# Residual additions of chunks 1 to 7 on GpSimd between sublayers, with the sum of squares four chunks behind

**Profiler page.** The page is one execution under the profiler, slowest core; times in us unless marked ns, Lnnn a source line. Parts: engine busy times, 40 slices in busy tenths (PEclk is TensorE's granted clock), DMA queues, the critical chain, the costliest instruction groups (busy, mean ns, idle before and its releaser), DMA issues.

```text
span 1389.6 us, 24055 instructions
## 1 busy us (share of the span) xinstructions
PE 1266.4 (91%) x9033; PEld 1202.5 (87%) x9033; DVE 936.1 (67%) x1555; ACT 655.4 (47%) x1100; POOL 290.0 (21%) x214
## 2 busy tenths in 40 slices
PE   5999999999367899999989999999966689999998
PEld 4999999889255899999989999987964479999998
DVE  3766644779996676664476665466999957766543
ACT  3544444444365654444455444454335475544432
POOL 3000000546461610000020000035564425000000
PEclk9999999999757999999999999999985599999998
DMA  5454555523200435454535455553340023545451
GB/s 173 141 184 159 164 173 164 161 92 125 87 0 1 161 122 181 151 165 156 165 119 184 154 171 164 164 190 122 106 138 1 0 70 123 173 160 180 144 167 58
DMA packets 179540, 184.63 MB, mean 133 GB/s; under 512 B 6627, under 2 KB 174827, under 8 KB 179470
## 3 DMA queue, kind: packets, MB, share of 16 engines
q1 hardware_dynamic: 178030, 181.93, 40.6%
q0 software_dynamic: 1056, 1.62, 0.5%
q10 hardware_dynamic: 384, 0.13, 0.0%
HBM read 179.73 MB, written 3.93 MB: 132 GB/s over the span
## 4 chain that ended last, share of the span: by engine, by line
PE 68%; DVE 25%; ACT 3%; issue 3%; DMA 0%; DVEq 0%; SPq 0%; ACTq 0%
PE ps L1110 21%; PE ps L1112 20%; PE ps L1111 20%; DVE yc L950 6%; DVE score L866 2%; DVE acc L736 2%; DVE m L864 2%; DVE x L757 2%; DVE hl L722 2%; DVE upd L749 1%; DVE prob L981 1%; DVE prob L969 1%; DVE ropb L839 1%; PE ps L1340 1%; DVE proj L843 1%
## 5 line engine op out<-in xcount | busy, mean ns | idle before, releaser
L1110 PE MATMUL ps<-hh,wlo 128*128 128x288 f32 x1920 | 575.8, 300 | 19.2 <-DVE hl L722 10.1
L1111 PE MATMUL ps<-hl,whi 128*128 128x288 f32 x1920 | 567.6, 296 | 0.0
L1112 PE MATMUL ps<-hh,whi 128*128 128x288 f32 x1920 | 565.8, 295 | 0.0
L712 DVE TENSOR_TENSOR wlo<-raw,whi 128x1024 fp32r<-128x1024 f32 (+1 forms) x269 | 320.5, 1193 | 287.0 <-ACT whi L403 283.7
L403 ACT ACTIVATE whi<-raw 128x1024 fp32r<-128x1024 f32 (+1 forms) x336 | 347.4, 1035 | 236.5 <-PE ps L1112 213.2
L1110 PEld LDWEIGHTS ps<-hh,wlo 128*128 128x128 f32 x1920 | 361.2, 188 | 27.5 <-issue 14.2
L1112 PEld LDWEIGHTS ps<-hh,whi 128*128 128x128 f32 x1920 | 362.7, 189 | 0.0
L1111 PEld LDWEIGHTS ps<-hl,whi 128*128 128x128 f32 x1920 | 361.9, 188 | 0.6
L1050 POOL TENSOR_TENSOR wlo<-raw,whi 128x1024 fp32r<-128x1024 f32 x67 | 166.3, 2499 | 492.1 <-ACT whi L403 492.0
L1110 PE MATMUL ps<-ghi,wlo 128*128 128x288 f32 x704 | 208.4, 296 | 0.0
L1111 PE MATMUL ps<-glo,whi 128*128 128x288 f32 x704 | 207.7, 295 | 0.0
(11 more groups left out here) (202 smaller groups left out, 1186.5 us busy)
## 6 DMA issues: line engine op xcount, KB each, us to landing
raw<-in_ffn_w_up SPq DMA_DIRECT2D x88, 1024.0 KB, 5.1
raw<-in_ffn_w_down SPq DMA_DIRECT2D x32, 1024.0 KB, 5.1
raw<-in_w_in SPq DMA_DIRECT2D x24, 1024.0 KB, 5.2
raw<-in_ffn_w_down SPq DMA_DIRECT2D x16, 768.0 KB, 4.5
raw<-in_w_out SPq DMA_DIRECT2D x8, 1024.0 KB, 5.1
kc<-in_cache_k SPq DMA_DIRECT2D x2, 1024.0 KB, 8.1
vc<-in_cache_v SPq DMA_DIRECT2D x2, 1024.0 KB, 8.3
xrow<-in_x_prompt SPq DMA_DIRECT2D x1, 1024.0 KB, 5.4
```

Source lines behind the costliest of these rows:

```text
L712: dve.tensor_tensor(wlo[:, split_slot, 0:n, :], raw[:, raw_slot, 0:n, cols], whi[:, split_slot, 0:n, :].bitcast(F32), ALU.subtract).then_i ...
L1110: pe.matmul(out, wlo[:, slot, k, :], hi, start=start, stop=False)
L1111: pe.matmul(out, whi[:, slot, k, :], lo, start=False, stop=False)
L1112: return pe.matmul(out, whi[:, slot, k, :], hi, start=False, stop=stop)
```

**Old kernel.**

| what | value |
|---|---|
| median of 3 runs | 1393.87 us (1392.57 to 1399.64) |
| span of the profiled execution | 1389.6 us |
| own time of the profiled execution | not listed apart from its span |
| TensorE matmul busy | 1266.4 us, 91% |
| VectorE busy | 936.1 us, 67% |
| ScalarE busy | 655.4 us, 47% |
| GpSimd busy | 290.0 us, 21% |
| mean granted clock of TensorE | 0.941 of full speed |

**Computes.**

```python
def rms_norm(x, g):
    xf = x.astype(jnp.float32)
    y = xf * lax.rsqrt(jnp.mean(xf * xf, axis=-1, keepdims=True) + EPS)
    return (y * g.astype(jnp.float32)).astype(x.dtype)

def half_step_ffn(x, g_pre, g_post, w_up, w_down):
    h = rms_norm(x, g_pre) @ w_up
    gate, up = h[..., :D_FF], h[..., D_FF:]
    y = (jax.nn.silu(gate) * up) @ w_down
    return x + 0.5 * rms_norm(y, g_post)

def encoder_layer(x, pos, past, lw):
    x = half_step_ffn(x, lw['ffn1_norm_pre'], lw['ffn1_norm_post'], lw['ffn1_w_up'], lw['ffn1_w_down'])
    h = rms_norm(x, lw['mix_norm_pre'])
    m, new_state = hybrid_mixer(h, pos, past, ...)
    x = x + rms_norm(m, lw['mix_norm_post'])
    x = half_step_ffn(x, lw['ffn2_norm_pre'], lw['ffn2_norm_post'], lw['ffn2_w_up'], lw['ffn2_w_down'])
    return x, new_state
```

**Patch.** At the five boundaries VectorE adds only chunk 0 to the residual; GpSimd adds chunks 1 to 7 (`add_x`). The squares have four buffers in place of two, and GpSimd adds the square of chunk c - 4 to `accx` after the addition of chunk c, and the last four squares at the end. VectorE scales chunks 1 and 2 ahead of the first low half, and chunk c + 3 behind the low half of chunk c. A semaphore of its own, `gained_ready`, counts the scaled chunks. The two new buffers lie where `ysq` lies too. The last residual of the kernel, which no sublayer follows, stays on VectorE.

```diff
--- before.py
+++ after.py
@@ -116,8 +116,12 @@
         y = sb("y", [P, KD * T])
         cinv = sb("cinv", [P, CO])
         accx = sb("accx", [P, T])
-        sq = sb("sq", [P, 2, T])
+        sq_at = at[0]
+        sq = sb("sq", [P, 4, T])
+        sq_end = at[0]
+        at[0] = sq_at + 2 * T * 4
         ysq = sb("ysq", [P, 2 * T])
+        assert at[0] == sq_end
         acc = sb("acc", [P, T])
         root = sb("root", [P, T])
         rinv = sb("rinv", [P, T])
@@ -235,6 +239,7 @@
         y_saved = sem("y_saved")
         acc_ready = sem("acc_ready")
         rcol_ready = sem("rcol_ready")
+        gained_ready = sem("gained_ready")
         rb_done = sem("rb_done")
         ss_done = sem("ss_done")
         proj_saved = sem("proj_saved")
@@ -413,9 +418,9 @@
                 for c in range(KD):
                     act.wait_ge(x_ready, 8 * s + c + 1)
                     act.activation(hh[:, c, :], x[:, c, :], ACT.Copy, scale=par[:, g + c:g + c + 1]).then_inc(hh_ready, 1)
-                    if c >= 2:
-                        act.wait_ge(accx_ready, 10 * s + c + 1)
-                    act.activation(sq[:, c % 2, :], x[:, c, :], ACT.Square).then_inc(sq_ready, 1)
+                    if c >= 4:
+                        act.wait_ge(accx_ready, 10 * s + c - 1)
+                    act.activation(sq[:, c % 4, :], x[:, c, :], ACT.Square).then_inc(sq_ready, 1)
 
             def pre_root(s):
                 act.wait_ge(sx_done, s + 1)
@@ -673,9 +678,9 @@
             for rel in range(4):
                 split_quad(0, 0, rel, old=False)
             for c in range(KD):
-                if c >= 2:
-                    act.wait_ge(accx_ready, c + 1)
-                act.activation(sq[:, c % 2, :], x[:, c, :], ACT.Square).then_inc(sq_ready, 1)
+                if c >= 4:
+                    act.wait_ge(accx_ready, c - 1)
+                act.activation(sq[:, c % 4, :], x[:, c, :], ACT.Square).then_inc(sq_ready, 1)
 
             act.wait_ge(taps_T, 1)
             act.activation(taps[:], bank(1, n=DEPTH * CT * TAPS), ACT.Copy).then_inc(par_ready, 1)
@@ -741,19 +746,16 @@
                 dve.reciprocal(rcol[:], rcol[:]).then_inc(rcol_ready, 1)
                 dve.wait_ge(y_saved, 8 * s + 8)
                 dve.wait_ge(rb_done, s + 1)
-                chain = {}
 
                 def gained(c):
                     if c >= 2:
                         dve.wait_ge(x_ready, 8 * (s + 1) + c - 1)
                     dve.scalar_tensor_tensor(out=upd[:, (c % 2) * T:(c % 2 + 1) * T], in0=y[:, c * T:(c + 1) * T],
                                              scalar=par[:, g + c:g + c + 1], in1=bank(6, lo=8),
-                                             op0=ALU.mult, op1=ALU.mult).then_inc(dve_chain, 1)
-                    n_chain[0] += 1
-                    chain[c] = n_chain[0]
+                                             op0=ALU.mult, op1=ALU.mult).then_inc(gained_ready, 1)
 
                 def add(c):
-                    dve.wait_ge(dve_chain, chain[c])
+                    dve.wait_ge(gained_ready, 8 * s + c + 1)
                     dve.tensor_tensor(x[:, c, :], x[:, c, :], upd[:, (c % 2) * T:(c % 2 + 1) * T],
                                       ALU.add).then_inc(x_ready, 1)
 
@@ -761,13 +763,11 @@
                 if hq_next is not None:
                     add(0)
                     gained(1)
-                    low_x(hq_next, g_next, 0)
-                    add(1)
-                    for c in range(2, KD):
-                        gained(c)
-                        add(c)
-                        low_x(hq_next, g_next, c - 1)
-                    low_x(hq_next, g_next, KD - 1)
+                    gained(2)
+                    for c in range(KD):
+                        low_x(hq_next, g_next, c)
+                        if c + 3 < KD:
+                            gained(c + 3)
                 else:
                     for c in range(KD):
                         if c < KD - 1:
@@ -1054,14 +1054,39 @@
                 for rel in range(4):
                     split_lo(u0 + 4 * i + rel, rel // 2, rel, rel % 2)
 
+            def clear_x(s):
+                pool.memset(accx[:], 0.0).then_inc(accx_ready, 2)
+
+            def sum_chunk(s, c):
+                pool.wait_ge(sq_ready, 8 * s + c + 1)
+                pool.wait_ge(accx_ready, 10 * s + c + 2)
+                pool.tensor_tensor(accx[:], accx[:], sq[:, c % 4, :], ALU.add).then_inc(accx_ready, 1)
+
             def sum_x(s):
 
                 pool.wait_ge(sq_ready, 8 * s + 1)
-                pool.memset(accx[:], 0.0).then_inc(accx_ready, 2)
+                clear_x(s)
                 for c in range(KD):
-                    pool.wait_ge(sq_ready, 8 * s + c + 1)
-                    pool.wait_ge(accx_ready, 10 * s + c + 2)
-                    pool.tensor_tensor(accx[:], accx[:], sq[:, c % 2, :], ALU.add).then_inc(accx_ready, 1)
+                    sum_chunk(s, c)
+
+            def add_x(s, c):
+
+                pool.wait_ge(gained_ready, 8 * (s - 1) + c + 1)
+                pool.tensor_tensor(x[:, c, :], x[:, c, :], upd[:, (c % 2) * T:(c % 2 + 1) * T],
+                                   ALU.add).then_inc(x_ready, 1)
+
+            def add_and_sum_x(s):
+
+                pool.wait_ge(x_ready, 8 * s + 1)
+                for c in range(1, KD):
+                    add_x(s, c)
+                    if c == 3:
+                        pool.wait_ge(sq_ready, 8 * s + 1)
+                        clear_x(s)
+                    if c >= 4:
+                        sum_chunk(s, c - 4)
+                for c in range(KD - 4, KD):
+                    sum_chunk(s, c)
 
             def split_last(u):
 
@@ -1082,7 +1107,7 @@
                     with nc.allow_non_contiguous_dma(reason="8 head-weight columns"):
                         pool.dma_start(wtail[:, :, d:d + n], w_in[:, :, c0:c0 + n]).then_inc(tail_in, 16)
                 split_last(u)
-                sum_x(3 * m + 1)
+                add_and_sum_x(3 * m + 1)
                 pool.wait_ge(lo_ready, u + 4)
                 step(u + 4, 0)
                 with pool.Fori(1, 6) as i:
@@ -1097,10 +1122,10 @@
                     pool.tensor_tensor(dst, dst, prod[:, n % 3, :], ALU.add).then_inc(pconv_ready, 1)
                 step(u + U_IN + 4, 0)
                 step(u + U_IN + 4, 1)
-                sum_x(3 * m + 2)
+                add_and_sum_x(3 * m + 2)
                 if m < DEPTH - 1:
                     split_last(ffn_unit(2 * m + 2))
-                    sum_x(3 * m + 3)
+                    add_and_sum_x(3 * m + 3)
 
 
         @block.tensor
```

**After the run.** The edit hardly moved the run time (+0.45%).

| kernel | median, us | range, us | ratio to the kernel before | 95% interval |
|---|---|---|---|---|
| before, 7 runs | 1394.01 | 1392.51 to 1399.64 | 1 | |
| changed, 7 runs | 1400.11 | 1397.57 to 1403.16 | 1.0045 | 1.003 to 1.006 |

The account below looks back on a forecast made before the run. The prediction took GpSimd's longer row, for whose sums TensorE stops in program order, as the bound at five boundaries: some 2 us later each, 1.5 after gaps, 5 x 1.5 = 7.5 us slower, giving 1401 us, range 1391 to 1407.

Parts of the forecast that it names:

- What could be won: At the five boundaries TensorE waits for VectorE's low halves; at most some 3 us can be won at each.
- GpSimd's row: First feed-forward block to mixer: 15 operations at 0.9 us, memset 0.4, eight low halves at 0.3, ending at 259.5.
- The mechanism of the meeting: VectorE's reads from two SBUF tiles wait for GpSimd, and the reverse; each low half costs GpSimd about 0.3 us.
- The start: At a boundary, the third scaled chunk ahead of the first low half delays the start about 0.4 us, hidden in TensorE's wait.
- The size: TensorE stops at the sum of squares until some 2 us beyond the old time; 1.5 per boundary remain, 7.5 us slower.
- the band of 0.5%: Outcome for the whole kernel: time within 0.5% of the kernel before, chance 0.38.
- slower: Outcome for the whole kernel: slower than the kernel before, beyond the 0.5%, chance 0.48.
- The way to the other side: Engines hardly delay each other: sums end at 255.9, some 1.5 us per boundary won, 1386 us; chance of faster 0.14.

**Why the prediction came near, and where its steps were off.**

**The main cause.** The changed kernel is slower (1400.11 us against 1394.01, ratio 1.0045, interval 1.003 to 1.006) because GpSimd, which now does seven additions beside the eight sums of squares (into `accx`) at each boundary, ends the sums 1.1 to 2.2 us later than before, and TensorE has the matmul that needs them in the middle of the next sublayer's first step (its first four weight units). It stands there 2.4 to 2.5 us at three boundaries and 0.65 us at two, 8.7 us in all, with two weight units behind it that need no sum. This is shown by a run: with that one matmul moved behind these two units, and nothing else altered, the wait was gone and the kernel took 1393.77 us, level with the kernel before (1393.15 on that chip); the same move in the kernel before gave 1393.10, nothing. In the changed kernel the work behind the first step started 3.03 to 3.05 us after the last sum at each of the five boundaries.

**What could be won.** The prediction put the gain of prompter low halves (VectorE's part of each chunk, which TensorE needs before it can take the chunk) at no more than 3 us a boundary. The last low half indeed came 1.3 to 1.9 us earlier, and at the first boundary TensorE was at the sum of squares 15.58 us after the reciprocal with which VectorE opens a boundary, in place of 17.35. All of that and more was then spent in the wait, which ended at 18.06.

**GpSimd's row.** The prediction summed 15 operations at 0.9 us, 0.4 for the memset and 8 x 0.3 for low halves that meet it, which ends 19.5 us after that reciprocal. Measured were 17.5 to 18.2. Two terms were too large. An operation follows the one before it by 0.77 us or so (247.12, 247.89, 248.65 with the low halves cut short), since the next starts under the tail of the one before. And eight low halves cost 1.45 us together, not 2.4: with them cut to 16 of 288 tokens the sums ended that much earlier. Not in the sum were the weight splits of VectorE. They fall on the last sums at three boundaries: there the last five sums of a row took 5.4 to 5.5 us, and 4.66 and 4.67 behind the mixers, where VectorE's split started under the last of them only (496.49, with the sums' end at 497.00).

**The mechanism of the meeting** was right: an operation of VectorE that reads two tiles of SBUF and one of GpSimd wait for each other. The low half that began at 249.32 took its 0.52 us, and the addition that GpSimd began 0.13 us behind it took 1.06 in place of 0.80; the scaling, which reads PSUM for one operand, took its 0.50 us throughout. The Trainium skill, page "SBUF — State Buffer", section "Who interferes with whom", says that a VectorE instruction with two SBUF inputs contends with a GpSimd instruction that reads SBUF, and calls the port pair that they share an exclusive lock. This trace agrees that the one that comes second waits; it lost 0.26 us, less than the 0.39 that the low half still had to run.

**The start.** The prediction said that the third scaled chunk, put ahead of the first low half, would delay TensorE's start by 0.4 us. TensorE started 0.3 to 0.8 us later, but for another reason. With that chunk put back behind the low half, TensorE's first matmul at the first boundary came 4.45 us after the reciprocal, as with the change (4.44). GpSimd's first addition began at 242.95, 0.19 us ahead of the first low half, which then took 0.90 us in place of 0.52; and in either order these two meet. The later start cost nothing in the end, as the prediction said, since the end of the first step followed the sums. That chunk's early place is in fact needed: without it GpSimd's second addition waits 0.82 us, and the kernel took 1406.27 us.

**The size.** The prediction let TensorE stop until some 2 us beyond the old time of the sum of squares; measured were 0.1 to 1.1 us. Of these 2 us it counted 1.5 a boundary; the first steps ended 0.77 us later on average (0.17 to 1.24), 3.8 us in place of 7.5, while the whole loss was 6.1. So the 1401 us came so near partly by luck: the boundaries cost half of what was summed, and the traces have the rest elsewhere (below). The measured 0.45% lies within the band of 0.5%, which had a chance of 0.38, and not in "slower", which had 0.48. The smaller losses are those of the two boundaries behind the mixers, as the sums end earlier there (17.46 and 17.50 against 17.9 to 18.2), with a weight split under the last of them only. That TensorE waited for just 0.65 us there has another cause: it ran its first matmuls at half its clock (0.24 us from one to the next in place of 0.13) and came late to the sum of squares itself.

**The way to the other side.** The prediction held that 1386 us would come out if the engines hardly delayed each other. With the low halves cut to 16 of 288 tokens the additions took an undisturbed 0.79 to 0.83 us, the sums ended at 15.9 to 16.8 us, and the kernel still took 1394.25: TensorE then came to the sum of squares earlier as well, and waited 6.4 us.

**What stays open.** 2.4 us of the 6.2 between the spans lie outside the five first steps. Behind its first step each stretch without a mixer is as long as before, within 0.01 us, but the one with the first mixer is 2.0 us longer in the changed kernel and that with the second 1.4; the start and the end of the kernel give 1.0 back. The mixers' loss comes late, some 190 to 200 us after the reciprocal, where TensorE's granted clock in the sparse attention is longer at half. The 20 us from 185 us after the reciprocal, first and second mixer, in the kernel before and then in the changed one (window, length, busy us and number of instructions by engine, granted clock, DMA share, GB/s):

```profile
424.96:444.96 20.00, 15.78 (x70) 10.35 (x71) 11.73 (x36) 9.50 (x27) 0.00 (x0) 0.84 0.00 0
1103.17:1123.17 20.00, 15.63 (x66) 10.16 (x66) 11.29 (x36) 9.34 (x26) 0.00 (x0) 0.82 0.00 1
```

```profile
424.75:444.75 20.00, 16.55 (x57) 10.59 (x57) 10.17 (x33) 7.18 (x20) 0.92 (x1) 0.69 0.00 0
1106.88:1126.88 20.00, 16.51 (x55) 10.37 (x55) 10.53 (x33) 6.66 (x21) 1.45 (x2) 0.67 0.00 1
```

Whether the change brings this about or chance is not settled. A stretch with a mixer has 72 to 87 us at half the clock in the six traces, and with only the matmul moved in the kernel before, one such stretch took 241.5 us and the other 237.4. In the kernel without the wait the first steps end 10.9 us earlier than with it, and 7.1 us earlier than in the kernel before, and still it is level with the kernel before. Its stretches without a mixer are indeed 1.0 to 1.5 us shorter; in its mixers that is lost again, in part by the norm's factor, which comes no earlier and which the mixer's rotary products wait for, and in part by the half clock. How much of that is chance was not settled either.

**What to carry to other kernels.**

Work that moves to an idle engine joins whatever this engine already has in that stretch: add up its row there, at the pitch that the trace shows, and look at who reads its end and where that reader stands in its own program order. Here the reader was a matmul with two units of free work behind it. Its wait of 8.7 us in program order cost 6 us of time, as much as the change had lost, and moving the reader back behind the free work gave them back. GpSimd's undisturbed additions took 0.80 us where VectorE's took 0.45 or 0.46, which is 1.7 to 1.8 times as long. The Trainium skill, page "GPSIMD Engine Reference", section "Engine selection", gives about twice as slow for two inputs; these traces come near that.

**What was not expected of the hardware.**

After a wait of TensorE for the sums its granted clock sometimes stood at half (1.2 in place of 2.4 GHz) just when the work went on: with the third scaled chunk put later at three of the five boundaries (waits of 2.4 to 2.5 us; not behind the two of 2.0 and 2.5), with the low halves cut short at two (1.9 us each; not behind a third of 1.9), and in the changed kernel's profile at none, with three waits of 2.4 to 2.5 us. So the length of the wait alone does not tell which of them it follows. Where it did, about 13 matmuls followed each other in 0.24 us in place of 0.13, so that the wait cost 1.4 us more than it lasted.
